# Waiting for each of the first two mLSTM chunks' loads, and a third gate tile in front of the first chunk

## The diff under test

SyncE waits until the five loads of chunk 0 have landed before it issues those of chunk 1, and until these have landed before it issues the output gates' loads. All engines' counts of gate tiles move by one: three tiles (24 to 26) instead of two stand in front of chunk 0, and of the four extra tiles in the rounds of chunks 2 to 5 the last is dropped.

```
-    M_TILE0 = DEC_TILES + 2
-    AT_NUM = [M_TILE0 + 2 * c + 1 + min(max(0, c - 2), 4) for c in CH]
+    M_TILE0 = DEC_TILES + 3
+    AT_NUM = [M_TILE0 + 2 * c + 1 + min(max(0, c - 2), 3) for c in CH]
     AT_TR = [n + 1 for n in AT_NUM]
-    AT_NEXT = [n + (2 <= c < 6) for c, n in enumerate(AT_TR)]
+    AT_NEXT = [n + (2 <= c < 5) for c, n in enumerate(AT_TR)]
...
                 load(0)
+                sp.wait_ge(n_l[0], 80)
                 load(1)
+                sp.wait_ge(n_l[1], 80)
                 for h in range(H):
                     sp.dma_start(mo_g[:, h], ZT[Z_MO + h, :, 0:SEQ]).then_inc(n_mo, 16)
                 load(2)
```

## What the kernel has to compute

```
z = jnp.einsum('btd,de->bte', h, p['w_in'])
mq, mk, mv, mo, mif, dq, dk, dv, gm, gd = split_columns(z)
...
def step(carry, blk):                       # one chunk of the prompt
    ...
    s = jnp.einsum('bthd,bshd->btsh', qb, kb) * jnp.exp(logD)
    num = jnp.einsum('btsh,bshv->bthv', s, vb) + inter[..., None] * jnp.einsum('bhvd,bthd->bthv', C, qb)
    den = jnp.sum(s, axis=2) + inter * jnp.einsum('bhd,bthd->bth', n, qb)
    h = num / jnp.maximum(jnp.abs(den), jnp.exp(-m_t))[..., None]
    C_new = decay[..., None, None] * C + jnp.einsum('bsh,bshv,bshd->bhvd', w_end, vb, kb)
    ...
out = jax.nn.sigmoid(mo) * h.reshape(B, T, W_M)
merged = (jax.nn.sigmoid(gm) * jnp.einsum('btw,wd->btd', hm, p['w_proj_m'])
          + jax.nn.sigmoid(gd) * jnp.einsum('btw,wd->btd', hd, p['w_proj_d']))
```

## Baseline

| | before |
|---|---|
| median of 3 runs | 1964.59 us (1964.07 to 1968.75) |
| profiled execution, its time / span | 1965.96 us / 1964.2 us |
| TensorE busy | 1783.3 us (91%) |
| VectorE, ScalarE, GpSimd busy | 757.0, 507.9, 148.9 us |
| DMA | 190.36 MB, mean 97 GB/s |
| granted TensorE clock, mean | 0.958 |

### One profiled run, no edit

The page is one execution under the profiler, slowest core; times in us unless marked ns, Lnnn a source line. Parts: engine busy times, 40 slices in busy tenths (PEclk is TensorE's granted clock), DMA queues, the critical chain, the costliest instruction groups (busy, mean ns, idle before and its releaser), DMA issues. The chain is left out here.

```text
span 1964.2 us, 27623 instructions
## 1 busy us (share of the span) xinstructions
PE 1783.3 (91%) x11604; PEld 1702.3 (87%) x11604; DVE 757.0 (39%) x1004; ACT 507.9 (26%) x811; POOL 148.9 (8%) x223
## 2 busy tenths in 40 slices
PE   5999899999979969979998489999999999999994
PEld 3899888888878758969998489999999999999993
DVE  3422144444511224445511734344344344434435
ACT  5221134434323225331111622111111111211102
POOL 3000000000010014300000530000000000000001
PEclk7999999999989989989999689999999999999997
DMA  7665243231257275322411410111111111011005
GB/s 247 215 216 176 86 141 105 84 116 48 83 147 220 89 199 149 95 85 96 154 60 39 155 65 23 65 44 44 43 44 44 43 61 49 22 66 43 22 1 194
DMA packets 159315, 190.36 MB, mean 97 GB/s; under 512 B 13505, under 2 KB 137905, under 8 KB 159154
## 3 DMA queue, kind: packets, MB, share of 16 engines
q1 hardware_dynamic: 135128, 169.08, 26.8%
q10 hardware_dynamic: 23312, 19.30, 3.1%
q0 software_dynamic: 752, 0.16, 0.1%
HBM read 146.67 MB, written 41.83 MB: 96 GB/s over the span
## 5 line engine op out<-in xcount | busy, mean ns | idle before, releaser
L157 PE MATMUL ps<-acts_hi,w_hi 128*128 128x352 f32 x1488 | 325.4, 327 | 21.7 <-DVE acts_lo L2100 10.0
L157 PE MATMUL ps<-acts_hi,w_lo 128*128 128x352 f32 x1488 | 322.0, 324 | 0.0
L157 PE MATMUL ps<-acts_lo,w_hi 128*128 128x352 f32 x1488 | 321.6, 324 | 0.0
L157 PEld LDWEIGHTS ps<-acts_hi,w_hi 128*128 128x128 f32 x1488 | 254.5, 190 | 24.2 <-issue 20.6
L157 PEld LDWEIGHTS ps<-acts_hi,w_lo 128*128 128x128 f32 x1488 | 256.5, 189 | 0.0
L157 PEld LDWEIGHTS ps<-acts_lo,w_hi 128*128 128x128 f32 x1488 | 254.2, 189 | 0.0
L2569 DVE TENSOR_TENSOR f_t<-f_t,ps 128x1056 f32<-128x1056 f32 x88 | 110.3, 1254 | 168.1 <-PE ps L157 168.1
L142 DVE TENSOR_TENSOR w_lo<-w_raw,w_hi 128x2048 fp32r<-128x2048 f32 x63 | 145.8, 2315 | 71.1 <-ACT w_hi L138 71.1
L138 ACT ACTIVATE w_hi<-w_raw 128x2048 fp32r<-128x2048 f32 x63 | 120.6, 1914 | 154.9 <-PE ps L157 152.0
L1235 PE MATMUL ps<-acts_hi,w_hi 128*128 128x352 f32 x384 | 131.8, 343 | 23.9 <-ACT gate_out_t L1812 13.1
L1120 PE MATMUL ps<-acts_hi,w_hi 128*128 128x352 f32 x384 | 133.5, 348 | 9.1 <-PEq L314 4.8
(11 more groups left out here) (365 smaller groups left out, 2388.1 us busy)
## 6 DMA issues: line engine op xcount, KB each, us to landing
w_raw<-in_w_in SPq DMA_DIRECT2D x22, 1024.0 KB, 5.5
w_raw<-in_w_up SPq DMA_DIRECT2D x22, 1024.0 KB, 5.1
w_ada_chunks<-in_w_ada ACTq DMA_DIRECT2D x16, 1024.0 KB, 7.6
w_raw<-in_w_down SPq DMA_DIRECT2D x11, 1024.0 KB, 4.9
z_scratch<-out_z SPq DMA_DIRECT2D x48, 176.0 KB, 1.8
w_ada_chunks<-in_w_ada SPq DMA_DIRECT2D x8, 1024.0 KB, 8.6
z_scratch<-stage SPq DMA_DIRECT2D x12, 528.0 KB, 3.0
z_scratch<-squashed SPq DMA_DIRECT2D x24, 176.0 KB, 3.4
```

What stands on the lines that cost most here:

```text
L157: mm = pe.matmul(ps[:, bank + b, 0:TB], w[wi][:, k, j * P:(j + 1) * P], (a_hi, a_lo)[ai][:, k, b * TB:(b + 1) * TB], start=(n == 0), stop= ...
```

## Measured

New time over old: 1.0057, so slower.

| | before | after |
|---|---|---|
| median of 6 runs | 1965.22 us (1963.81 to 1969.3) | 1977.16 us (1975.73 to 1979.43) |
| ratio, 95% interval | | 1.0057 [1.0044, 1.007] |
| profiled execution, its time / span | 1965.96 / 1964.2 us | 1975.93 / 1974.2 us |
| granted TensorE clock, mean | 0.958 | 0.950 |

The change made the kernel slower by 0.57%; the medians differ by 11.9 us. A second set of runs gave 1.0061 [1.0047, 1.0075].

What follows compares the result with a forecast made beforehand. The prediction took TensorE to be bound in this stretch by the one store and load queue. Later store 4 us, reordered work 3.5 and 2 us, sum 9.5 us slower; forecast 1973 us, range 1966 to 1981.

Steps and rivals of the forecast that it cites:

- Waiting for chunk 0 would not bring it in much sooner, and chunk 1 would land later: SyncE's loads: chunk 0 lands near 710.5 us, before 711.47; chunk 1, held until then, near 721.5 instead of 720.62.
- The store that everything stands behind: Tile 24's store, which frees the buffer for tile 26's eviction: lands near 737.5 us, 4 us later.
- The output gates' and chunk 2's issue: SyncE's issue of these loads ahead of tile 24's store: 8 us, where it took 14 us before.
- the store's landing: Tile 24's store, from issue to landing: 8 us, as before.
- Work that used to be ahead of the store: Exponential with table load, chunk 0's weights, chunk 1's scores, about 3.5 us; chunk 0's output and state products, 2 us.
- chunk 0's products: Chunk 0's output and state products, now behind tile 24's store: 2 us.
- one term: The later landing of tile 24's store: 4 us.
- the other: The work now behind tile 24's store instead of ahead of it: 3.5 us and 2 us.
- A little would be won back: Later in the phase, a little of the 9.5 us may be regained; no size given.
- The weak step: In the store and load queue, what counts is when tile 24's store lands, and the new waits make that later.

## Looking back

### Why the prediction was right

The kernel became slower, 1977.16 us against 1965.22, a ratio of 1.0057 [1.0044, 1.007]; forecast were 1973 us, 1966 to 1981, from a sum of 9.5 us. The main cause: the two waits make SyncE hold everything behind the first two chunks' loads back by 10.6 us (the output gates' loads went out 23.0 us after the first load of chunk 0 instead of 12.4), in time in which the DMA engines were on average only 0.66 and 0.56 busy. The moved gate tile makes this worse, because its eviction, and chunk 0's copy behind it on ScalarE, need a store from that late part of the queue (that of the first tile of the phase, tile 24): TensorE stood 16.48 us for the copy. The waits alone gave a ratio of 1.0027 [1.0018, 1.0037], the tile alone 1.0018 [1.0009, 1.0027].

Point by point:

- Waiting for chunk 0 would not bring it in much sooner, and chunk 1 would land later. Right: a chunk's last load takes 9.4 us to land with only its own chunk's loads beside it, chunk 0 had landed 11.5 us after the first load (713.60 - 702.08) instead of 12.2 (711.47 - 699.25), and chunk 1 was used 23.0 us after the first load (725.12 - 702.08) instead of 21.4 (720.62 - 699.25).
- The store that everything stands behind would land 4 us later. It was 5.2 us: 39.6 us after the first load against 34.4. The output gates' and chunk 2's issue was put at 8 us and took 7.5 (725.10 to 732.55); the store's landing was put at 8 us and took 9.2 (732.55 to 741.72).
- Work that used to be ahead of the store would cost 5.5 us behind it. Chunk 2's transposes began 56.2 us after the first load instead of 42.6. Less the 3.9 us of the tile that is now done before them, that is 9.6 us later, so 4.4 us beside the 5.2. The parts are near those forecast: from the store's landing to the next gate tile it took 5.5 us (741.72 to 747.20) instead of 1.8 (733.66 to 735.47), 3.7 more where 3.5 were forecast, and chunk 0's products took 1.7 us (752.65 to 754.36) where 2 were forecast. That gate tile itself took 5.4 us instead of 6.4, which the forecast had not counted. So in this trace the sum came out right (9.6 for 9.5) because one term was 1.2 us too small and the other 1.1 us too large.
- A little would be won back. The phase, from its first gate tile to the merge projections, was 187.1 us against 178.8, 8.3 us more, so 1.3 of the 9.6 came back in this trace. In a second trace of the same kernel nothing did: chunk 3 stood 10.5 us later and the phase took 191.0 us, 12.2 more. The rest of the first trace's difference of 10 us lies outside: the phase began 2.8 us later, behind the same instructions, and what follows it was 1.1 us shorter. Both traces of the changed kernel began the phase at 702.3 us, those of the other kernels between 698.6 and 701.1; whether that is the spread of single executions isn't settled.
- The weak step: that the landing of the one store is what counts. It was the last wait in this order, but not the whole cost. With that store alone put in front of chunk 1's loads, the 16.48 us wait vanished and the kernel still took 1.0029 [1.0019, 1.004] of before, because the next eviction waited 16.29 us for the next store. With all three stores of the front tiles in front it still took 1.0027 [1.0016, 1.0039], because chunk 2's loads and a later tile's store were late (3.95 and 6.02 us on TensorE).
- What settled it: the moved tile without the waits, and with two stores in front of the output gates, took 0.998 [0.997, 0.9989] of before. So the moved tile is a loss of 3.5 us while its store is late, and the tile together with two early stores is a gain of about 4 us; how much of this the early stores alone would give was not run. The waits cost some 5 us alone and about 9 us beside early stores (1.0027 against 0.998, kernels that also differ in the exact place of the stores).

The parts need not add: 0.27% and 0.18% make 0.45%, and both together measured 0.57% and 0.61%, with intervals from 0.44% on. In the traces it is the other way round: up to the start of chunk 3 the waits alone cost 6.4 us and the tile alone 6.1, both together 9.6 and 10.5, less than the sum. Where the kernel's time beyond the sum comes from isn't settled. What ScalarE's order contributes by itself isn't either: with ScalarE alone put back, so that it evicts the third tile behind chunk 0's and chunk 1's copies, the changed kernel took 1.0033 [1.0021, 1.0044], but the store landed 2.7 us later in the traced execution.

The Trainium skill bears on two of these steps. Its page "DMA: Bandwidth & Descriptors", section "Queues, rings and completion order", says that each DMA engine consumes a ring's descriptors in order. By that a store issued behind 3.3 MB of loads starts behind them, and the traces agree: the same kind of store landed 1.8 to 2.0 us after issue where the loads issued before it had landed, 7.6 and 7.9 us right behind chunk 1's loads, and 7.3 to 9.8 us behind the output gates and chunk 2. So in the kernel that gained, the store landed early because it was issued early, 13.1 us after the first load (714.03 - 700.90) against 30.5 in the changed one (732.55 - 702.08). The same page, section "Anatomy of one DMA — SWDGE (gpsimd) path", says, in its account of DMAs issued by GpSimd, that DMA engines don't wait on semaphores; the wait is held by the issuing sequencer before it dispatches. The traces agree for SyncE's queue: while SyncE waited, from 704.99 to 713.60 and from 716.16 to 725.10, it issued nothing, and the engines fell to 42 GB/s.

### What to carry to other kernels

A wait on the issuing queue "so that the first load lands sooner" holds back everything that this queue has yet to issue, stores included; before putting one in, look whether the first load is slowed by what follows it at all, or by its own latency. When an engine gets one more piece of work through a double buffer ahead of a critical step, the store that frees the buffer should be issued ahead of the next bulk loads too (1.0018 of before with the stores late, 0.998 with two of them early): look up who releases the buffer, and where that DMA stands in its queue. If removing one wait only hands it to the next store, the queue is late as a whole, and what makes it late is to be removed.

### What the runs showed of the hardware that was not expected

The loads that repeat one row for all partitions set a chunk's landing, not the loads of k, v and q. Each of the two is 256 KB, like the others, written from a 512-byte piece of a row per head; issued within 2.1 us of the first, they landed 7.3 and 9.4 us after issue (k: 2.9 us). That they take 9 us was in the trace of the kernel before; what they leave unused was not expected: while hardly anything but them was in flight, the DMA engines were 0.35 to 0.47 busy and moved 42 to 75 GB/s, against 374 GB/s for the output gates with chunk 2. Why they are that slow no run here tells.
